# Expert rows weighted by slot, and both choices added onto the residual rows by accumulating loads

## What was changed

The routing weight is split into three bfloat16 parts, each multiplied into the one-hot matrix of places, and 24 small matmuls turn them into one weight for each slot (`slot_weight`). The two copies out of PSUM in the expert loop multiply by it, so that rows in `y_dram` are weighted already. The gather for the fourth expert waits for these matmuls, since its destination lies over the one-hot matrices. At the end GpSimd, no longer SyncE, waits for the scatters and issues eight loads of 0.5 MB with an add as their accumulate operation: for k = 0 the four tiles, then for k = 1 the four tiles, each once the tile's first load has landed. VectorE's combinations are gone, and all four tiles are scaled by VectorE, none by ScalarE and GpSimd.

```diff
+        weight_part, weight_rest = sb("weight_part", [P, 3, TOPK, TILES], BF16), sb("weight_rest", [P, TOPK, TILES])
+        slot_weight = sb("slot_weight", [P, COLS])
...
+        place_weight = [part(front, TOPK * TILES * COLS // 2).bitcast(BF16)
+                        .rearrange("p (n s) -> p n s", n=TOPK * TILES) for _ in range(3)]
...
@@ SyncE
-            for b in range(SETS):
-                sp.wait_ge(scattered[b], turns * 16)
-            for t in range(TILES):
-                sp.dma_start(y_pairs[t], y_dram[t * P * TOPK:(t + 1) * P * TOPK, :]
-                             .rearrange("(p k) d -> p (k d)", k=TOPK)).then_inc(y_in[t], 16)
...
@@ GpSimd
             for b in range(SETS):
+                if b == SETS - 1:
+                    pool.wait_ge(weights_done, 1)
                 gather(0, b)
...
-            pool.wait_ge(gain_in, 48)
-            for t in range(2):
-                pool.wait_ge(scaled, t + 1)
-                pool.tensor_tensor(h2_rows[:, t, :], h2_rows[:, t, :], gain_row[:, :], ALU.mult).then_inc(out_ready[t], 1)
+            for b in range(SETS):
+                pool.wait_ge(scattered[b], turns * 16)
+            pool.tensor_tensor(pool_tick[:, 0:1], ones[0:1, 0:1], ones[0:1, 0:1], ALU.add)
+            for k in range(TOPK):
+                for t in range(TILES):
+                    if k:
+                        pool.wait_ge(y_in[t], 16)
+                    pool.dma_start(x_rows[:, t, :], y_dram[t * P * TOPK:(t + 1) * P * TOPK, :]
+                                   .rearrange("(p k) d -> p k d", k=TOPK)[:, k, :], accum_op=ALU.add).then_inc(y_in[t], 16)
...
@@ TensorE
+            for i in range(3):
+                pe.wait_ge(weights_placed, i + 1)
+                for n in range(TOPK * TILES):
+                    mm = pe.matmul(bank[6][:, 0:COLS], slot_hot[:, n, :], place_weight[i][:, n, :],
+                                   start=(n + i == 0), stop=(n == TOPK * TILES - 1 and i == 2))
+            mm.then_inc(weights_done, 1)
...
+                        elif c == 0 and half:
+                            pe.wait_ge(weights_ready, 1)
...
@@ ScalarE
-                act.activation(y_slot[:, b, 0:512], bank[5][:, :], ACT.Copy).then_inc(y0_copied, 1)
+                act.activation(y_slot[:, b, 0:512], bank[5][:, :], ACT.Copy, scale=slot_weight[:, bass.ds(it * SETS + b, 1)]).then_inc(y0_copied, 1)
...
+            act.wait_ge(weights_ready, 1)
             evac_xT(0, 0)
...
             def square_x(t):
-                act.wait_ge(x2_ready, TOPK * (t + 1))
+                act.wait_ge(y_in[t], 16 * TOPK)
...
-            square_x(0)
-            square_x(1)
-            last_root(0)
-            last_root(1)
-            scale_x(0)
-            square_x(2)
-            scale_x(1)
-            last_root(2)
-            square_x(3)
-            last_root(3)
+            for t in range(TILES + 1):
+                if t < TILES:
+                    square_x(t)
+                if t:
+                    last_root(t - 1)
...
@@ VectorE
+            own.step(dve.tensor_copy(weight_part[:, 0, :, :], weight[:, :, :]))
+            own.step(dve.tensor_tensor(weight_rest[:, :, :], weight[:, :, :], weight_part[:, 0, :, :], ALU.subtract))
+            own.step(dve.tensor_copy(weight_part[:, 1, :, :], weight_rest[:, :, :]))
+            own.step(dve.tensor_tensor(weight_part[:, 2, :, :], weight_rest[:, :, :], weight_part[:, 1, :, :], ALU.subtract))
+            for i in range(3):
+                dve.tensor_tensor(place_weight[i], place_hot,
+                                  weight_part[:, i, :, :].rearrange("p k t -> p (k t)").unsqueeze(2)
+                                  .to_broadcast([P, TOPK * TILES, COLS]), ALU.mult).then_inc(weights_placed, 1)
...
-                dve.tensor_copy(y_slot[:, b, 512:1024], bank[6][:, :]).then_inc(y1_copied, 1)
+                dve.tensor_scalar(y_slot[:, b, 512:1024], bank[6][:, :], slot_weight[:, bass.ds(it * SETS + b, 1)], None,
+                                  ALU.mult).then_inc(y1_copied, 1)
...
+            dve.wait_ge(weights_done, 1)
+            dve.tensor_copy(slot_weight[:, :], bank[6][:, 0:COLS]).then_inc(weights_ready, 1)
...
-            def combine(t, k):
-
-                if k == 0:
-                    dve.wait_ge(y_in[t], 16)
-                dve.scalar_tensor_tensor(out=x_rows[:, t, :], in0=y_pairs[t][:, k * D:(k + 1) * D],
-                                         scalar=weight[:, k, t:t + 1], in1=x_rows[:, t, :], op0=ALU.mult,
-                                         op1=ALU.add).then_inc(x2_ready, 1)
-                dve.wait_ge(x2_ready, TOPK * t + k + 1)
...
             dve.wait_ge(gain_in, 48)
...
+            for t in range(TILES + 1):
+                if t < TILES:
+                    last_variance(t)
+                if t:
+                    last_refine(t - 1)
+                    finish(t - 1)
```

More of the change, by code:

```diff
@@ L224, in decoder_layer @@
                                             .rearrange("p (n s) -> p n s", n=TOPK * TILES) for _ in range(3))
-        y_pairs = [set0[:, 0:2 * D], set0[:, 2 * D:4 * D], set1[:, 0:2 * D], set1[:, 2 * D:4 * D]]
+        place_weight = [part(front, TOPK * TILES * COLS // 2).bitcast(BF16)
+                        .rearrange("p (n s) -> p n s", n=TOPK * TILES) for _ in range(3)]
         bank = [ctx.enter_context(nc.psum_tensor(f"bank{i}", [P, 512], F32)) for i in range(8)]
@@ L254, in decoder_layer @@
         mixed, x1_ready, h2_ready, h2_stored = sem("mixed"), sem("x1_ready"), sem("h2_ready"), sem("h2_stored")
+        weights_placed, weights_done, weights_ready = (sem(n) for n in ("weights_placed", "weights_done", "weights_ready"))
         turned2, h2T_ready, routed = sem("turned2"), sem("h2T_ready"), sem("routed")
@@ L267, in decoder_layer @@
         y_in = [sem(f"y_in{t}") for t in range(TILES)]
-        x2_ready, sq2_done, stored = sem("x2_ready"), sem("sq2_done"), sem("stored")
-        refined, scaled, out_ready = sem("refined"), sem("scaled"), [sem(f"out_ready{t}") for t in range(TILES)]
+        sq2_done, stored = sem("sq2_done"), sem("stored")
+        out_ready = [sem(f"out_ready{t}") for t in range(TILES)]
         def hT_part(part, t, half):
@@ L1065, in last_root @@
                 root(var[:, t:t + 1], rs[:, t:t + 1], lambda: act.wait_ge(root_in, 12 + t), root_ready)
-            def scale_x(t):
-                act.wait_ge(refined, t + 1)
-                act.activation(h2_rows[:, t, :], x_rows[:, t, :], ACT.Copy, scale=rs[:, t:t + 1]).then_inc(scaled, 1)
-            square_x(0)
-            square_x(1)
-            last_root(0)
-            last_root(1)
-            scale_x(0)
-            square_x(2)
-            scale_x(1)
-            last_root(2)
-            square_x(3)
-            last_root(3)
+            for t in range(TILES + 1):
[3 more added lines that the diff above has]
+                    last_root(t - 1)
         @block.vector
@@ L1480, in last_refine @@
                 refine(var[:, t:t + 1], rs[:, t:t + 1], nt[:, t:t + 1])
-                if t < 2:
-                    dve.sem_inc(refined, 1)
             def finish(t):
```

## The computation

```python
x = x + concat(norm(o_A), norm(o_B), norm(o_C)) @ w_out      # residual rows
h = rms_norm(x, ln2_g)
# two experts k = 0, 1 for each token, with weights e_w[token, k]
y = sum_k e_w[:, k] * (silu(h @ w_gate[e_k]) * (h @ w_up[e_k])) @ w_down[e_k]
out = rms_norm(x + y, final_norm_g)
```

## Where the time went without the edit

| | |
|---|---|
| median of 3 runs | 538.02 us (537.67 to 539.56) |
| profiled execution, its own time | 537.83 us |
| its span in the trace | 536.1 us |
| TensorE busy | 454.1 us (85%) |
| VectorE busy | 337.0 us (63%) |
| ScalarE busy | 274.5 us (51%) |
| GpSimd busy | 104.8 us (20%) |
| chain that ended last | PE 79%, DVE 10%, DMA 4%, issue 3%, ACT 2% |

### Profiler output for the unedited kernel

One profiled execution on the slowest core, in us unless ns is written; L12 is line 12 of the kernel. 1 busy time (PEld: TensorE's weight loads), 2 busy tenths in 40 slices (PEclk: granted clock), 3 DMA queues, 4 the chain that ended last, 5 costly groups with the idle time before them and its releaser, 6 DMA issues.

```text
span 536.1 us, 6922 instructions
## 1 busy us (share of the span) xinstructions
PE 454.1 (85%) x2158; PEld 339.6 (63%) x2158; DVE 337.0 (63%) x710; ACT 274.5 (51%) x534; POOL 104.8 (20%) x154
## 2 busy tenths in 40 slices
PE   1699999999999999999998921999999999998300
PEld 1477767677776777777777811577777777776200
DVE  2946575757566536375236473496996996986176
ACT  4525454536463649365113422585975875875132
POOL 3010000000000000001000003133573664564311
PEclk9999999999999999999999755799999999999755
DMA  7148121212121211000005599289899899710263
GB/s 274 57 142 348 48 78 39 78 39 78 39 78 39 78 40 40 0 2 0 1 17 219 200 378 406 69 357 354 307 397 382 329 401 376 307 35 19 65 283 156
DMA packets 16436, 87.88 MB, mean 164 GB/s; under 512 B 4514, under 2 KB 4642, under 8 KB 11682
## 3 DMA queue, kind: packets, MB, share of 16 engines
q1 hardware_dynamic: 11234, 79.26, 38.5%
q0 software_dynamic: 5184, 8.40, 4.2%
HBM read 85.55 MB, written 12.58 MB: 183 GB/s over the span
## 4 chain that ended last, share of the span: by engine, by line
PE 79%; DVE 10%; DMA 4%; issue 3%; ACT 2%; POOLq 0%; SPq 0%; ACTq 0%; DVEq 0%; POOL 0%
PE bank L501 25%; PE bank L743 5%; PE bank L749 4%; PE bank L748 4%; PE bank L750 4%; PE bank L526 3%; PE bank L592 3%; PE bank L770 3%; PE bank L537 3%; PE bank L728 3%; PE bank L774 3%; PE bank L623 3%; PE bank L772 3%; PE bank L547 3%; PE bank L624 3%
## 5 line engine op out<-in xcount | busy, mean ns | idle before, releaser
L501 PE MATMUL bank<-hT_high,w_qv_high 128*128 128x512 f32 x128 | 53.6, 419 | 1.7 <-DVE hT_low L1122 1.6
L863 ACT ACTIVATE attn<-attn,neg_max 128x128 f32<-128x128 f32 (+3 forms) x48 | 26.7, 558 | 48.7 <-DVE neg_max L1153 48.6
L501 PE MATMUL bank<-hT_high,w_qv_low 128*128 128x512 f32 x128 | 51.0, 399 | 0.0
L501 PE MATMUL bank<-hT_low,w_qv_high 128*128 128x512 f32 x128 | 51.0, 398 | 0.0
L1406 DVE TENSOR_TENSOR set_low<-set,gu_high 128x1024 fp32r<-128x1024 f32 x36 | 42.9, 1218 | 3.3 <-ACT gu_high L998 2.8
L998 ACT ACTIVATE gu_high<-set 128x1024 fp32r<-128x1024 f32 x36 | 37.0, 1060 | 9.5 <-issue 7.3
L432 POOL TENSOR_SCALAR_AFFINE_SELECT wide<-wide 128x128 f32<-128x128 f32 x8 | 3.3, 411 | 190.1 <-ACT wide L923 190.1
L748 PE MATMUL bank<-gu_high,xT_high 128*128 128x512 f32 x96 | 38.9, 405 | 0.0
L749 PE MATMUL bank<-gu_high,xT_low 128*128 128x512 f32 x96 | 37.7, 393 | 0.0
L1153 DVE CUSTOM_DVE_ANT_0 attn<-bank,attn 128x128 f32<-128x128 f32 (+3 forms) x48 | 22.2, 488 | 18.1 <-issue 18.0
L457 POOL COPY scatter_at<-slot_to 128x1 int32 x16 | 17.7, 1107 | 77.1 <-DVE wide L1430 77.1
(11 more groups left out here) (231 smaller groups left out, 1152.3 us busy)
## 6 DMA issues: line engine op xcount, KB each, us to landing
set<-w_expert SPq DMA_DIRECT2D x12, 2048.0 KB, 10.6
w_raw<-w_qkv SPq DMA_DIRECT2D x24, 512.0 KB, 3.6
set<-w_expert SPq DMA_DIRECT2D x12, 1024.0 KB, 12.2
attn<-w_expert SPq DMA_DIRECT2D x4, 2048.0 KB, 11.5
mixer_w<-w_out SPq DMA_DIRECT2D x1, 4096.0 KB, 13.9
attn<-w_expert SPq DMA_DIRECT2D x4, 1024.0 KB, 6.4
set<-y_dram SPq DMA_DIRECT2D x4, 1024.0 KB, 7.9
x_rows<-x SPq DMA_DIRECT2D x4, 512.0 KB, 6.7
```

Of the source, the lines that this page charges most:

```text
L501: mm = pe.matmul(dst[:, :], w_split[w][of_w][:, c, :], hT[of_h][:, c, :], start=(c + k == 0), stop=(c == KC - 1 and k == 2))
L863: act.activation(prob[:, u % 4, 0:w], prob[:, u % 4, 0:w], ACT.Exp, bias=neg_max[:, u:u + 1], scale=-1.0, accum_out=den[:, u:u + 1]).then_ ...
```

## Measured

The edit cost 0.62% of the run time.

The changed kernel takes 541.28 us (median of 16 runs, 540.08 to 543.13), the kernel before, run beside it, 537.98 us. The ratio is 1.0062, with a 95% interval of 1.0048 to 1.0077: slower by 0.6%, or 3.3 us. The span of the profiled execution is 540.4 us against 536.1 us.

A forecast was written before the change was run, and what follows sets the result against it. The adding loads at the end set the time: issued at 506.9, landed near 529.5 at about 216 GB/s, plus 7.9 us gives 537.4 against 536.1. That adds 1.3 us, so 539.3 us by measured time, range 528.5 to 548.

The forecast's parts named there:

- the mechanism: Tail: adding loads fetch residual and expert rows, so payload flows at about 216 GB/s and 4.19 MB needs 19.4 us.
- two terms of the sum: Tail: adding loads from issue at 506.9 to last landing near 529.5 us, then 7.9 us to the end.
- the strongest rival: Tail: fetching the residual costs nothing extra, loads end near 519.5, kernel about 529.5 us; faster by over 0.5% had 0.28.
- The weighting: Behind routing and in expert loop: extra products, 24 small matmuls and scaled evictions, ready before gathered rows; counted as nothing.
- The length of the loads: Tail: eight adding loads issued at 506.9, first bytes at about 509.4, last landing near 529.5 us.
- The 7.9 us behind the last rows: End of kernel: square, root, scaling and store after the last rows, taken as the same 7.9 us as before.

## Review

### Why the prediction was nearly right

The forecast was 539.3 us, slower by 0.24%, within a range of 528.5 to 548, with "within 0.5%" and "slower by over 0.5%" at 0.36 each. Measured were 541.28 us, slower by 0.6%: the mechanism was right, and two terms of the sum were too small, by some 2 us together. The range was wide enough to hold the strongest rival too (529.5 us), so that the time lies in it says little; what bears the forecast out is the rate of the loads.

**The main cause, as forecast: an adding load moves half as much per microsecond.** The forecast was that eight loads which add onto the residual rows would flow at about 216 GB/s, since the residual has to be fetched too, and would so take 22.6 us, about as long as plain loads and VectorE's eight additions together had. In the changed kernel the transfer engines are fully occupied and deliver 211 to 213 GB/s in the steady stretch, where the plain loads before the change delivered 432 GB/s. With the add taken out of these same eight loads, and nothing else changed, they flow at 351 to 373 GB/s and the kernel takes 534.2 us, some 7 us less than with it. With the waits of the second loads for the first taken away, and the second choice added onto other rows, the kernel takes 541.7 us, so it is the rate, and not the chain of waits, that sets the 24.4 us between the last scatter and complete rows. That the second read is what fills the engines is in keeping with these numbers but not shown alone: no run told a second read from a slow adder. The Trainium skill ("Collectives: The Full Stack", section "The bandwidth ceiling: the fold count and why AG ≠ RS ≠ AR") says of ReduceScatter, in which the transfer engines add, that it runs at half the rate of the copying AllGather because the add needs two source reads, and not because the add costs cycles. The factor agrees with this case's traces: 211 against 432 GB/s, or against the 351 to 373 GB/s of the same eight loads without the add, whose engines were busy for 0.93 to 0.99 of the time.

**Where the gain went.** The change did take eight VectorE additions of 1.3 us off the path. What they had hidden was the load, 4.19 MB in ten microseconds; what stands in their place is the same 4.19 MB at half the rate, with nothing to hide it. The rows are complete 24.45 us behind the scatter, against 21.72 us before.

The change took off more than the additions. In the kernel before, GpSimd scaled two tiles by the gain in this stretch, and beside each of these two instructions one of VectorE's took far longer than its like (timeline of the kernel before):

```profile
520.56 2.34 POOL L477 TENSOR_TENSOR wide<-wide,gain_row 128x1024 f32<-128x1024 f32 x1 [16.26 <-ACT wide L1070]
520.64 2.28 DVE L1097 TENSOR_TENSOR nt<-rs 128x1 f32<-128x1 f32 x1
...
524.82 2.34 POOL L477 TENSOR_TENSOR wide<-wide,gain_row 128x1024 f32<-128x1024 f32 x1 [1.91 <-ACT wide L1070]
...
525.03 3.20 DVE L1469 SCALAR_TENSOR_TENSOR x_rows<-set,weight,x_rows 128x1024 f32<-128x1024 f32 x1
```

A step of 0.16 us took 2.28 and an addition of 1.28 us took 3.20, together 4.0 us more; the kernel with the slot weights and the old tail shows the same two (2.33 and 3.26 us), and after the change, with no such work on GpSimd, there is none. That GpSimd holds VectorE here is read from these coincidences; no run took its scaling away alone. If it does, 4.0 of the 21.72 us before were not additions, and against a tail without them, its scaling done elsewhere at no cost, the adding loads would lose some 7 us, not 2.7 (an estimate from these rows).

**The weighting costs nothing that shows, as forecast.** With the slot weights and the scaled evictions alone, and plain loads and VectorE additions at the end, the kernel took 537.54 us against 537.72 us (within some 1.2 us either way). Behind the routing there were 3.5 us to spare: the weights were ready at 329.7 us, and TensorE got its first rows at 333.2 us.

**The length of the loads was too small.** The forecast put 22.6 us between the first issue and the last landing (506.9 to 529.5); it took 23.8 us (507.89 to 531.71). In the first stretch at full occupation, 512 to 516 us, only 169 GB/s came, not 211: (211 - 169) x 4 / 211 = 0.8 us. The rest is the steady rate, 211 and not 216 GB/s, which makes 0.4 to 0.5 us on 4.19 MB. Why the start is slow stays open; it is there without the wait chain too, at 190 GB/s, then 200. Before the first issue lie another 0.3 us, GpSimd's way from the scatter's landing to it, 0.64 us instead of 0.37.

**The 7.9 us behind the last rows were too small.** They were carried over from the kernel before; after the change it is 8.7 us from complete rows to the end. Before, ScalarE had the root of tile 2, the last tile but one, at 525.6 us, ahead of the last rows (528.25), so that VectorE refined and scaled tile 2 at once, until 530.3. After, the last landings come 2.4 us apart, and ScalarE squares tile 3 before it takes the root of tile 2 (timeline of the kernel after):

```profile
531.73 1.06 ACT L1077 ACTIVATE wide<-x_rows 128x1024 f32<-128x1024 f32 x1 [0.96 <-DMA x_rows<-y_dram]
...
533.01 0.20 ACT L828 ACTIVATE rs<-rs 128x1 f32<-128x1 f32 x1
...
533.34 0.20 ACT L828 ACTIVATE rs<-rs 128x1 f32<-128x1 f32 x1
...
534.09 1.28 DVE L1492 SCALAR_TENSOR_TENSOR wide<-x_rows,rs,gain_row 128x1024 f32<-128x1024 f32 x1
535.29 0.15 DVE L1102 TENSOR_TENSOR nt<-rs 128x1 f32<-128x1 f32 x1
```

The instructions of L828 are the roots of tile 2 and of tile 3. So VectorE scales tile 2 from 534.09 us on, while the root of tile 3 is there at 533.54, and refines that root only at 535.29. From the last rows to this refinement it takes 3.6 us, against 2.7 before (528.25 to 530.96), and that is the 0.8 us behind the rows, within 0.1. This is read from the two traces. With tile 2 scaled behind tile 3 the kernel took 542.4 us, no gain, since then both stores wait; an earlier root of tile 2 on ScalarE was not tried.

**The rival's price was too low.** The case in which the add costs nothing was put at 529.5 us. The same eight loads without the add come nearest to it, and that kernel took 534.2 us: the loads flowed at 351 to 373 GB/s, and from the last tile's square (522.79 us) to the end (532.4) it took 9.6 us, since the tiles came faster than VectorE scaled them.

**The start of the tail was 0.7 us later** than in the trace of before (507.26 against 506.53 us). The four other kernels with the same code up to there show it anywhere from 505.8 to 507.9 us, so it is not shown to be a cost of the change.

### What to carry to other kernels

An add in transit is not free: here it cost about what twice the bytes would have cost. Compare that with the engine work that it removes, and remember that this work ran beside the plain load. Here a load at 432 GB/s and VectorE's work beside it had the rows complete in 21.7 us; the adding load at 211 GB/s alone took 24.4. When a last stage gets a new pacemaker, the order of the work behind it has to be counted again: which engine still holds an earlier tile when the last one arrives.

### What the runs showed of the hardware

- GpSimd needs longer to issue an adding load than a plain one of the same shape: 0.86 us against 0.53 us for 128 pieces of 4 KB. Issued one behind another, four took 3.67 us against 2.18 us. At 211 GB/s this stays hidden, since 0.5 MB takes 2.5 us.
- Beside each of GpSimd's two 128x1024 multiplications (2.34 us) a VectorE instruction took 1.9 to 2.2 us longer than its like, in both kernels that have them.
- The profile counts the bytes of an adding load once. With and without the add GpSimd's queue shows the same packets and megabytes between 500 and 541 us, but the packets took 1.85 times as long (56.1% and then 30.3% of the sixteen engines' time):

```profile
q0 software_dynamic: 1440, 4.42, 56.1%
```

```profile
q0 software_dynamic: 1440, 4.42, 30.3%
```

So in this case a share of over 1.0 beside 211 GB/s, half the usual figure, was the mark of such a load. From issue to landing a load took 9.7 us in the median with the add and 5.7 us without.
